# All-token projection units first, own-token units after, and token matrices loaded in two layouts

**Profile.** How to read it: one execution, slowest core, us unless ns; L and a number is a source line. 1 busy time by engine, 2 the same in 40 slices (tenths; PEclk the granted TensorE clock), 3 DMA queues, 4 the chain that set the end, 5 groups by cost and what they waited for, 6 DMA issues and landing times.

```text
span 602.3 us, 5969 instructions; the slowest of 8 cores (594.9 to 602.3 us)
## 1 busy us (share of the span) xinstructions
PE 504.4 (84%) x2416; PEld 245.1 (41%) x2416; DVE 112.6 (19%) x186; ACT 131.7 (22%) x219; POOL 38.7 (6%) x43
## 2 busy tenths in 40 slices
PE   6999999999999999999987667676758676667675
PEld 2778776667656574433322122221212222222221
DVE  2466543394532002111000000000000000000002
ACT  3476642762331323002100000000000000000000
POOL 1001220031310010100000000000000000000000
PEclk9999999999999999999999999999998999999999
DMA  7979997789889999999999999999999999999991
GB/s 217 327 223 311 337 351 251 223 276 299 275 262 320 342 337 344 337 331 337 340 340 344 331 334 341 342 341 342 339 324 343 342 346 322 338 344 338 346 329 64
DMA packets 30571, 188.76 MB, mean 313 GB/s; under 512 B 3216, under 2 KB 4112, under 8 KB 9296
## 3 DMA queue, kind: packets, MB, share of 16 engines
q1 hardware_dynamic: 30544, 188.39, 93.5%
HBM read 188.11 MB, written 0.26 MB: 313 GB/s over the span
## 4 chain that ended last, share of the span: by engine, by line
DMA 52%; PE 45%; ACT 1%; DVE 0%; SPq 0%; issue 0%; ACTq 0%
DMA raw<-wstream 24%; PE ps L851 18%; PE ps L858 14%; DMA A_late<-wstream 11%; DMA stage<-wstream 11%; DMA w_late<-wstream 4%; PE ps L934 3%; PE ps L1087 2%; PE ps L865 2%; DMA stage<-mem_in 1%; PE ps L871 1%; PE ps L890 1%; PE ps L902 1%; PE ps L1022 1%; PE ps L1000 1%; PE ps L1037 1%
## 5 line engine op out<-in xcount | busy, mean ns | idle before, releaser
L858 PE MATMUL ps<-raw,x1T_s 128*64 128x512 f32 x328 | 80.9, 606 | 26.9 <-DMA raw<-wstream 26.9
L851 PE MATMUL ps<-w_hi,A_hi 128*128 128x512 f32 x160 | 66.3, 414 | 0.6 <-DVE w_lo L656 0.6
L851 PE MATMUL ps<-w_hi,A_lo 128*128 128x512 f32 x160 | 62.6, 391 | 0.0
L851 PE MATMUL ps<-w_lo,A_hi 128*128 128x512 f32 x160 | 62.6, 391 | 0.0
L667 DVE TENSOR_TENSOR hT_s<-ps,silu_g 128x256 f32<-128x256 f32 x11 | 4.7, 425 | 307.2 <-PE ps L865 307.2
L656 DVE TENSOR_TENSOR w_lo<-raw,w_hi 128x1024 fp32r<-128x1024 f32 x38 | 49.5, 1312 | 39.6 <-ACT w_hi L448 39.0
L858 PEld LDWEIGHTS ps<-raw,x1T_s 128*64 128x64 f32 x328 | 19.5, 136 | 77.2 <-DMA raw<-wstream 54.9
L858 PE MATMUL ps<-w_late,x1T_s 128*64 128x512 f32 x152 | 36.9, 604 | 15.1 <-DMA w_late<-wstream 15.1
L448 ACT ACTIVATE w_hi<-raw 128x1024 fp32r<-128x1024 f32 x38 | 39.9, 1059 | 26.0 <-PE ps L851 24.4
L858 PE MATMUL ps<-raw,own_x 128*64 128x512 f32 x160 | 39.1, 605 | 0.0
L851 PEld LDWEIGHTS ps<-w_hi,A_hi 128*128 128x128 f32 x160 | 30.2, 189 | 14.7 <-issue 5.4
(11 more groups left out here) (175 smaller groups left out, 497.0 us busy)
## 6 DMA issues: line engine op xcount, KB each, us to landing
raw<-wstream SPq DMA_DIRECT2D x101, 1024.0 KB, 24.5
w_late<-wstream SPq DMA_DIRECT2D x24, 1024.0 KB, 29.0
A_late<-wstream SPq DMA_DIRECT2D x16, 1024.0 KB, 33.3
k_e<-wstream SPq DMA_DIRECT2D x9, 1024.0 KB, 25.4
keys_gla<-wstream SPq DMA_DIRECT2D x8, 1024.0 KB, 33.2
memory<-wstream SPq DMA_DIRECT2D x8, 1024.0 KB, 25.4
stage<-wstream SPq DMA_DIRECT2D x7, 1024.0 KB, 33.3
stage<-x_in SPq DMA_DIRECT2D x4, 512.0 KB, 8.3
```

Of the source, the lines that this page charges most:

```text
L851: mm = pe.matmul(ps[:, BANK[c] + t, :], tokens(2 * q + k, part, t), w[:, s, k, :], start=q == 0 and k == 0 and n == 0, stop=q == 7 and k = ...
L858: mm = pe.matmul(ps[k * TQ:(k + 1) * TQ, bank, :], stationary(k), raw[slot[u // 2]][:, 2 * (u % 2) + k, :], start=first, stop=last)
```

**Timings so far.**

| | before |
|---|---|
| median of 3 runs (lowest to highest) | 605.84 us (604.92 to 607.24) |
| the profiled execution: its time, its span | 604.43 us, 602.3 us |
| TensorE busy | 504.4 us (84%) |
| ScalarE, VectorE, GpSimd busy | 131.7, 112.6, 38.7 us |
| HBM read | 188.11 MB, mean 313 GB/s |

**Task.**

```python
xn = rms_norm(x, attn_norm); proj = xn @ w_in
g_q, g_k, g_v, g_r, g_f, g_b, n_q, n_k, n_v, m_q = split(proj)
y_gla = rms_norm(gla(g_q, g_k, g_v, log_sigmoid(gates) / 16)) * silu(g_r)   # 4 heads, both directions
y_na  = rms_norm(neighbourhood_attention(n_q, n_k, n_v, rpb))               # 8 heads of 64
kv    = rms_norm(mem) @ mem_wkv                                             # 256 memory tokens
y_mem = rms_norm(attention(m_q, *split(kv)))                                # 4 heads of 128
x = x + concat(y_gla, y_na, y_mem) @ w_out
gate, up = split(rms_norm(x) @ ffn_w13)
out = x + (silu(gate) * up) @ ffn_w2                                        # d_ff 5632
```

**Patch.** All twenty tiles of the all-token chunks come first, then the chunks of own tokens. Attention steps, evacuations and late slots get new places; there are four split slots instead of three and ten late slots instead of nine. Memory and tokens are loaded once transposed (for the stationary operands) and once by rows (for norms and later use), so the TensorE transposes of them go.

```diff
-UNIT_SLOTS = 3
-WARM_UP = (4, 3)
-LATE_SLOTS = (35, 42, 44, 48, 49, 50, 51, 52, 58)
-MK, MV, GQ, GKEY, MQ, NQ, NKEY, R0, NVAL, R1, GV0, GV1 = range(12)
+UNIT_SLOTS = 4
+WARM_UP = 8
+LATE_SLOTS = (39, 45, 51, 28, 29, 30, 31, 32, 33, 58)
+MK, MV, GKEY, NKEY, NVAL, GQ, MQ, NQ, R0, R1, GV0, GV1 = range(12)
...
-    every, own = tiles_of(GKEY, NKEY, NVAL), tiles_of(GQ, MQ, NQ, R0, R1)
-    mixed = [(every if i % 8 in (0, 3, 5) else own).pop(0) for i in range(len(every) + len(own))]
-    return tiles_of(MK, MV) + mixed + tiles_of(GV0, GV1)
+    return tiles_of(*range(CHUNKS))
...
-ATT = [("mem", 0, 4, 53), ("mem", 1, 5, 54), ("na", 0, 4, 73), ("na", 1, 5, 74), ("na", 2, 6, 87), ("na", 3, 7, 88)]
+ATT = [("mem", 0, 4, 63), ("mem", 1, 5, 64), ("na", 0, 4, 74), ("na", 1, 5, 75), ("na", 2, 4, 84), ("na", 3, 5, 85)]
...
-                    sp.wait_ge(*((g_scored, 2), (keyT, 2), (a_pv, 2), *[(unit_done, SPLIT[-1] + 1)] * (UNIT_SLOTS + 2), (px, 8)
+                    if n == LATE_SLOTS[0]:
+                        sp.wait_ge(keyT, 2)
+                    sp.wait_ge(*((g_ke, 2), (g_scored, 2), (a_pv, 2), *[(unit_done, SPLIT[-1] + 1)] * (UNIT_SLOTS + 2), (px, 8)
                                  )[LATE_SLOTS.index(n)])
...
-            for n in range(4, 8):
-                load(n)
-            sp.dma_start(const[:, P:C_COLS], consts[:, P:C_COLS]).then_inc(const_landed, 16)
-
-            sp.wait_ge(mT, 8)
-            sp.wait_ge(m_summed, 2)
...
+            load(4)
+            load(5)
+            for t in range(NT):
+                sp.dma_start(m_tok[t], mem_tok[t]).then_inc(mem_tok_landed[t], 16)
+            load(6)
+            load_xT(0)
+            load(7)
+            load_xT(1)
+            sp.dma_start(const[:], consts).then_inc(const_landed, 16)
+            load(8)
+            load_xT(2)
+            load(9)
+            load_xT(3)
+            sp.dma_start(gate_raw, gate_w.rearrange("p (k r) -> p k r", r=RANK)).then_inc(gate_landed, 16)
+            sp.wait_ge(mT_lo, 8)
             for i in range(4):
                 sp.dma_start(quarters[:, i], x_q[i]).then_inc(x_landed[i], 16)
-            for n in range(8, TILES):
+            for n in range(10, TILES):
                 load(n)
...
-            def stationary_hi(b, bank, gains, done):
+            def stationary_hi(b, src, gains, done):
                 for k in (2 * b, 2 * b + 1):
-                    last = act.activation(A_hi[:, k, :], ps[:, bank, (k % 2) * T:(k % 2 + 1) * T], ACT.Copy,
+                    last = act.activation(A_hi[:, k, :], src(k), ACT.Copy,
                                           scale=vcol[:, gains + k:gains + k + 1])
...
-                if u < 6:
-                    mem_T(u + 2)
-                if 9 <= u < 17:
-
-                    b = u - 9
-                    pe.wait_ge(x_landed[b // 2], 16)
-                    if b >= 2:
-                        pe.wait_ge(xT_lo, b - 1)
-                    tokens_T(b, XT_BANK[b]).then_inc(xT, 1)
```

More of the change, by code:

```diff
@@ L133, with build_layer @@
 PX_AT = (75, 76, 77, 78, 79, 80, 81, 82)
-PX_USED = (79, 80, 81, 82, 83, 84, 85, 86)
+PX_USED = (76, 77, 78, 79, 80, 81, 82, 83)
 Y_AT = [(12, 1, 85), (0, 5, 98), (4, 5, 106), (8, 6, 111)]
-def build_layer(nc, wstream, mem_in, x_in, vec, consts, maskb, gate_w, wg2s, bias_in, out):
+def build_layer(nc, wstream, memT, mem_tok, xT_in, x_in, vec, consts, maskb, gate_w, wg2s, bias_in, out):
     with ExitStack() as ctx:
@@ L168, in build_layer @@
         stage = sb("stage", [P, KT * T])
+        stage_T = stage[:].rearrange("p (k t) -> p k t", k=KT)
         quarters = stage[:].rearrange("p (i t c) -> p i t c", i=4, t=NT)
@@ L182, in build_layer @@
         early_place = na_place[:]
[L183 to L186, removed]
+        rT_place = A_place[:]
+        rT = following(rT_place, "rT", [P, 8, TQ])
         k_e = sb("k_e", [P, GH, 2, T])
@@ L190, in build_layer @@
         raw = [raw_ring[:, i] for i in range(RAW_SLOTS)] + [
-            k_e[:].rearrange("p h d t -> p h (d t)"), *(b[:].rearrange("p i (j c) -> p (i j) c", c=CH) for b in (keys_gla, memory)),
+            keys_gla[:].rearrange("p i (j c) -> p (i j) c", c=CH), k_e[:].rearrange("p h d t -> p h (d t)"),
+            memory[:].rearrange("p i (j c) -> p (i j) c", c=CH),
             *(w_late[:, i] for i in range(UNIT_SLOTS)), *(A_late[:, i] for i in range(2)),
@@ L206, in build_layer @@
         soft = following(early_place, "soft", [P, GH, 2, T])
-        junk = soft.rearrange("p h d t -> p (h d t)").rearrange("p (i c) -> p i c", c=CH)
+        soft_flat = soft.rearrange("p h d t -> p (h d t)")
+        junk = soft_flat.rearrange("p (i c) -> p i c", c=CH)
+        xT = [a.rearrange("p (k t) -> p k t", t=T) for a in (soft_flat, squares[:])]
+        m_tok = [k_e[:].rearrange("p h d t -> p (h d t)"), memory[:].rearrange("p i c -> p (i c)")]
         la = squares[:].rearrange("p (h d t) -> p h d t", h=GH, d=2)
-        sq_keys = gla_kT.rearrange("p h t -> p (h t)").rearrange("p (t c) -> p t c", t=NT)
+        keys_of = {MK: keys, GKEY: keys, NKEY: keys}
+        sq_keys = {MK: gla_kT.rearrange("p h t -> p (h t)").rearrange("p (t c) -> p t c", t=NT),
+                   NKEY: own[:]}
         wg2 = squares[0:4 * RANK, 1024:2048].rearrange("p (d c) -> p d c", d=2)
         scores = squares[:, 0:512].rearrange("p (i k) -> p i k", i=2)
-        probs = squares[:, 512:1024].rearrange("p (i k) -> p i k", i=2)
+        probs = scores
+        sq_own = squares[:, 512:1024]
+        rstd_diag = squares[:, 512:768].rearrange("p (t c) -> p t c", t=NT)
+        gT = squares[0:4 * RANK, 768:1024]
         probsT = squares[:, 1024:1536].rearrange("p (i t q) -> p i t q", i=2, t=NT)
@@ L256, in build_layer @@
         hi_ready, lo_ready, unit_done = sem("hi_ready"), sem("lo_ready"), sem("unit_done")
-        raw_first, mem_first, ident_landed = sem("raw_first"), sem("mem_first"), sem("ident_landed")
-        mem_landed = [sem(f"mem_landed{i}") for i in range(4)]
+        raw_first, memT_first = sem("raw_first"), sem("memT_first")
+        memT_landed = [sem(f"memT_landed{i}") for i in range(4)]
+        mem_tok_landed = [sem(f"mem_tok_landed{t}") for t in range(NT)]
+        xT_landed = [sem(f"xT_landed{i}") for i in range(4)]
         x_landed = [sem(f"x_landed{i}") for i in range(4)]
@@ L330, in _ @@
             first = wstream[0].rearrange("p (k c) -> p k c", c=CH)
[L331 to L334, removed]
+            x_q = x_in.rearrange("i p (t c) -> i p t c", t=NT)
+            sp.dma_start(stage[:, 0:512], memT[0, :, 0:512]).then_inc(memT_first, 16)
@@ L340, in _, with load_xT @@
                 load(i)
-            for n in range(4, 8):
-                load(n)
-            sp.dma_start(const[:, P:C_COLS], consts[:, P:C_COLS]).then_inc(const_landed, 16)
-            sp.wait_ge(mT, 8)
-            sp.wait_ge(m_summed, 2)
+            def load_xT(i):
+                sp.dma_start(xT[i // 2][:, 4 * (i % 2):4 * (i % 2) + 4].rearrange("p k t -> p (k t)"), xT_in[i]
+                             ).then_inc(xT_landed[i], 16)
+            load(4)
+            load(5)
+            for t in range(NT):
+                sp.dma_start(m_tok[t], mem_tok[t]).then_inc(mem_tok_landed[t], 16)
@@ L350, in _ @@
                 load(n)
-                if n == 9:
-                    sp.dma_start(gate_raw, gate_w.rearrange("p (k r) -> p k r", r=RANK)).then_inc(gate_landed, 16)
-                if n == 13:
+                if n == 17:
+                    sp.wait_ge(xT_lo, 8)
                     sp.dma_start(wg2, wg2s.rearrange("p (d c) -> p d c", d=2)).then_inc(wg2_landed, 16)
-                if n == 18:
+                if n == 20:
                     sp.dma_start(bias, bias_in.rearrange("p (j k) -> p j k", k=T)).then_inc(bias_landed, 16)
@@ L369, in inv_rms @@
                 pool.tensor_tensor(dst, dst, half[:, 0:dst.shape[-1]], ALU.pow).then_inc(ready, 1)
-            pool.memset(cum[:].rearrange("p h d t -> p (h d t)"), 0.0).then_inc(zeroed, 1)
+            pool.memset(own[:].rearrange("p i c -> p (i c)"), 0.0).then_inc(zeroed, 1)
             link(pool.memset(half[:], -0.5))
@@ L378, in _ @@
             pool.wait_ge(m_summed, 2)
+            pool.memset(cum[:, :, 0, T - 1:T], 0.0)
+            pool.memset(cum[:, :, 1, TQ:TQ + 1], 0.0).then_inc(cum_zeroed, 1)
             inv_rms(ssq_m, rstd_m, D, rstd_m_ready)
@@ L411, in _ @@
                                ).then_inc(bias_ready, 1)
+            norm_keys(NKEY, 1, ssq_nk, rstd_nk, ND)
             for i in range(2):
@@ L463, in evac_chunk @@
                         act.wait_ge(rstd_m_ready, 1)
+                    if c == MV:
+                        act.wait_ge(m_summed, NT)
                     if c == GKEY:
@@ L468, in evac_chunk @@
                         act.wait_ge(gkT, 1)
+                    if c == NVAL:
+                        act.wait_ge(g_la, 2)
                     for t in range(NT):
@@ L474, in evac_chunk @@
                         act.wait_ge(rstd_x_ready, 1)
```

(167 more changed lines are left out.)

43 lines of the change are left out of this document (17 added, 26 removed).

**Estimate beforehand.** TensorE was taken to limit the all-token units, the weight stream from about 300 us on. The span summed as 138 + 2 + 451 + 11 = 602 us, against 602.3; the predicted time was 606.5 us, range 599 to 614.

**After the run.** Run time went up by 1.3%.

| | before | after | ratio (95% interval) |
|---|---|---|---|
| chip of the prediction | 606.54 us (604.92 to 608.51) | 613.47 and 616.15 us | 1.013 (1.0093 to 1.0167) |
| another chip, both traced | 600.56 us (598.39 to 601.41) | 608.06 us (604.61 to 612.24) | 1.0154 (1.0086 to 1.0221) |

The change is slower, by 1.3% on the first chip and 1.5% on the second. In two of the four executions of the change on each chip, cores of one die were granted a mean clock of 0.91 to 0.96 and ended last: the first row leaves these two out, the second has them in, and without them it would be 604.6 and 605.2 us, a ratio of 1.007.

A forecast was written before the change was run, and what follows sets the result against it.

The forecast's parts named there:

- The end is set by how many tiles have landed when streaming becomes unbroken: Ring and late slots: about 28 of 174 tiles landed when the fortieth unit ends; 146 remain, at 3.09 us each.
- the fortieth unit ends at some 138 us: All-token stretch on TensorE: first unit near 14.5 us, 40 x 2.77 = 111 us, gate and small pieces about 12.
- 2 + 451 + 11 = 464 us: After the fortieth unit: 2 us, then 451 us to stream 146 tiles, then some 11 us of work after the last bytes.
- 4 MB more of token loads fall where DMA engines were idle and are hidden: Token loads in both layouts: the added 4 MB use idle DMA time and so add nothing to the span.
- 602 us of span, against 602.3: Whole kernel: 138 + 2 + 451 + 11 = 602 us of span with the change, against 602.3 before.
- The gain in TensorE time is thus paid back: TensorE path: removed transposes (0.44 us a pair) and a stall near 33 us, offset by tiles not fetched while late slots are closed.
- The named route to the slower side: Loads saturate the queue to about 70 us, late splits, fortieth unit 8 us later: 614 us; slower outcome had chance 0.32.

**Why the prediction was wrong: the sum was set against the wrong span.**

**The cause.** The change is slower because it puts all slow-eating tiles first. An all-token unit holds TensorE for 2.77 us, so a ring of eight slots gives back one slot in 5.5 us, while the DMA engines fetch a tile in 3.1 us; the late slots stay shut until the fortieth unit has ended, 137 us in. The mixed order let own-token tiles through in between, which TensorE finishes in 1.87 us. In one trace of each kernel from the second chip, at full granted clock over the first 180 us, means of eight cores:

| stretch, us | DMA share and GB/s before | after |
|---|---|---|
| 0 to 100 | 0.90, 293.5 | 0.97, 319.5 |
| 100 to 140 | 0.83, 267 | 0.56, 196 |
| 140 to 180 | 0.84, 274 | 0.99, 329 |
| 180 to 240 | 1.00, 339 | 1.00, 339 |
| 240 to 585 | 1.00, 338.5 | 1.00, 340 |

By 180 us that is 51.0 MB before and 52.9 MB after. Taking off token loads (4.19 and 8.39 MB) and the small tables (1.46 MB), it is 45.3 and 43.1 MB of weights: 43.2 and 41.1 tiles. From there both stream without a gap, so the 2.1 tiles are never made up; at 3.09 us each they are 6.6 us. The slightly faster stream of the change from 240 us on (340 against 338.5 GB/s) gives some 1.5 us of it back. Measured were 4.7 us between the mean spans of the two traces (599.6 and 594.9 us). The medians on this chip are 7.5 us apart (608.06 and 600.56 us), but only 4.3 us without the two executions of the change in which two cores of one die, at a mean granted clock of 0.94 to 0.95, ended 8 to 11 us behind the mean of the other six.

The Trainium skill, in "Perfetto Trace Analysis", section Optimization Strategy, says that where the most-contended engine changes over time, interleaving those regimes may help. This case agrees: the change, which undoes the interleaving, took 1.3% longer on the first chip, and 4.7 us of 594.9 us longer in the mean span of a core on the second.

**"The end is set by how many tiles have landed when streaming becomes unbroken": right, and shown.** The opening is the issue of the first load into a late slot. With 11.5 us of matmuls, whose results nothing uses, put into the changed kernel ahead of the opening, it came 10.75 us later, and the mean span was 10.36 us longer, than with the same matmuls put behind it. From opening to end the two took 463.9 and 464.2 us, so TensorE time behind the opening costs next to nothing. With six ring slots instead of eight, two tiles fewer were in, and opening to end was 469.6 us, 5.4 us more.

The Trainium skill, in "DMA: Bandwidth & Descriptors", section Anatomy of one DMA (the gpsimd path), says that DMA engines do not wait on semaphores, but the issuing sequencer does, before dispatch. The trace is in line with it for loads that SyncE issues: on one core of the first chip the first load into a late slot was issued at 137.74 us, when the fortieth unit had ended, and in the 20 us around it, from 120 to 140 us, the DMA share was 0.35.

**That the fortieth unit ends at some 138 us: right. That 2 + 451 + 11 = 464 us remain from there: right on the second chip, 5.4 us too short on the first.** On the second chip the opening came at 137.2 us (mean of eight cores), the end 462.4 us later. On the chip of the prediction it was 138.1 us and then 469.3 us (means of the six cores with a clock of 0.98 or more), for the stream ran at 335 GB/s there instead of the 339 that gave 3.09 us a tile: 146 tiles at 3.13 us are 457 us instead of 451.

**That 4 MB more of token loads fall where DMA engines were idle and are hidden: right for the loads by themselves.** With these loads alone, in the mixed order, the kernel took 600.69 us against 602.08 us, a ratio of 0.9978 (0.9959 to 0.9996). What the change loses, it loses by the order and what goes along with it.

**"602 us of span, against 602.3": the step that failed.** From these two figures the prediction took it that nothing is gained or lost. The sum was put together from the time of a unit and the price of a tile, which are nearly the same on every core (the stream of before ran at 337.9 GB/s in the mean of eight cores, at 339 on the slowest), so it stands for a typical core; 602.3 us was the slowest of eight cores that ended between 594.9 and 602.3 us, mean 597.5. Like against like, the sum already said 4.5 us slower, close to the 4.7 us of the two traces from the second chip. The slowest core lies 3.0 us above the mean before and 3.2 us after in these, so the spread cancels when both sides carry it. On the chip of the prediction typical cores ended 9.9 us later with the change (607.4 against 597.5 us): these 4.5 us, and the 5.4 us by which the stretch behind the opening was longer there than summed.

**"The gain in TensorE time is thus paid back": right in direction, sized too small.** It was more than paid back. I counted 28 tiles at the opening for the new order, and never counted what the old order has in by then. From the table above, at 140 us it has 32.8 tiles, against 28.6 with the change; by 180 us the change has caught up half of that.

**The named route to the slower side came about only in small.** It was that loads of tokens and tiles fill the queue up to about 70 us, the splits come late, and the fortieth unit ends 8 us later, for 614 us. The queue was full (DMA share 0.97 over the first 100 us), and on core 7 of the first chip the chain of waits has a wait for a tile up to 69.85 us:

```profile
47.23 22.62 DMA raw<-wstream
```

But TensorE stood idle for only 3.15 us from 15 to 80 us there, and the first unit began at 12.56 us instead of the 14.5 us of the sum, so the fortieth ended when forecast. That the time on the first chip, 613.5 and 616.2 us, came out near 614 us is luck.

**What stays open.** Why the first chip streamed at 335 GB/s with the change and 338 GB/s before (means of eight cores from 240 to 585 us) isn't explained; on the second chip the change streamed faster, at 340 against 338.5. Counted as above, the change had 40.6 tiles in by 180 us on the first chip (six cores) and before 43.1, which is 7.9 us; the slower stream behind that adds some 3 us, against 9.9 us measured. Nor is it known whether the change makes a loss of clock likelier: on the second chip two of four executions of the change had two cores at a mean clock of 0.94 to 0.95, and in none of eight executions of before was a core under 0.98. The order was not tried without the split slots, late slots and attention steps that go with it.

**What to carry to other kernels.**

Where one stage is limited by TensorE and the next by the weight stream, count for both orders how many tiles have landed at one moment from which neither stream pauses again (180 us here); that difference times the price of a tile is about the change in time (6.6 us counted, 4.7 us measured), and TensorE time behind that moment is worth little as long as TensorE has slack against the stream (here 11.5 us more behind the opening cost 0.4 us). Putting the slow consumers first lets the ring fill and the DMA engines stop, so fast consumers are best mixed in; whether more free slots would do as well was not tried. Set a sum for a typical core against typical cores, never against the slowest one.

**What the runs showed of the hardware.**

In four runs on one chip (the loads alone, the two with added matmuls, six slots) TensorE was granted a mean clock of 0.91 to 0.93 over the first 140 us (means of eight cores), and on the slowest core of each 0.81 to 0.87 from 30 to 45 us, between its two levels of 1.2 and 2.4 GHz (0.5 and 1.00), though it had been busy 13 to 14.6 of the 15 us before and was busy without a pause then. In the changed kernel on the second chip the same stretch had 1.00, on all eight cores. At 1.00 a unit took 2.77 us; in the run with the loads alone nine units took 27.88 us, 3.10 us each:

```profile
17.34 27.88 PE ps L878 x108
```

In the kernel with the matmuls behind the opening, which up to there is the changed kernel, the opening came at 143.1 us, against 137.2 us for the change on the second chip, and the time from there to the end was 464.2 and 462.4 us: the later opening passed to the end, as with TensorE work put ahead of it.

On the first chip two of the four cores of one die were granted 0.81 from 80 to 220 us, with TensorE busy without a pause, while the other two cores of that die, as busy, had 1.00.
